# A hybrid two-block transformer forward on one core: attention of the second block reordered, row scales moved, output projection by channel pairs

## The chip, the core and the metric

The kernel runs on one core of one Trainium2 chip. The metric is the device time of one execution in microseconds (us), as the median of runs. TensorE (PE) multiplies, VectorE (DVE) and ScalarE (ACT) do elementwise work, GpSimd (POOL) a little of it, SyncE (SP) issues the loads of the weights.

## What is computed

The first block (short convolution, stick-breaking attention, RWKV-7, spatial gating, a gated FFN) is touched only where it shares a helper. The second block works on 256 positions by 1024 channels in fp32 and has two layers; cut to what matters:

```python
def second_block(x, mem, ...):
    h = x
    for l in range(2):
        if l == 1:
            kv = rmsnorm(h, kv_norm) @ w_kv
            k_shared, v_shared = rmsnorm(k heads, k_norm), v heads      # 4 kv heads of 64
        proj = rmsnorm(h, norm_mix[l]) @ w_in[l]
        main, mq = proj[..., :768], proj[..., 768:]
        if l == 0:
            main_out = pool_mixer(main, pool_w[l], pool_scale[l])       # windowed means, 4 groups of 192
        else:
            q = rmsnorm(main as 12 heads, q_norm)
            main_out = swa_sink_attention(q, k_shared, v_shared, sinks) # window 128, ALiBi slopes, a sink per head
        mkv = rmsnorm(mem, mem_norm[l]) @ w_mem_kv[l]                   # 256 memory positions, 4 heads
        mem_out = memory_attention(rmsnorm(mq heads), rmsnorm(mk heads), mv)   # plain softmax
        h = h + concat([main_out, mem_out]) @ w_out[l]
        h = h + relu(rmsnorm(h, norm_mlp[l]) @ w_up[l]) ** 2 @ w_down[l]
```

`rmsnorm` divides by the root of the mean square plus 1e-6 and multiplies by a gain.

## The kernel before

All activations lie transposed, channels on partitions: x is 8 tiles of 128 channels by 256 positions. Weights stream through three slots as panels of 16 tiles of 128x128 (1 MB). SP loads a panel into `raw`; ACT rounds it to fp32r (`whi`, L1108), DVE takes the remainder (`wlo`, L1556). Activations are split in the same way into `xh` and `xl`. Each tile is three matmuls of 256 columns (`tile3`, L540 to L546): hi by hi, hi by lo, lo by hi; a panel has 48.

One list `W` (L309 to L364) orders all steps, and each engine walks it and runs its own handler of each step, in that order. Steps on one engine are so strictly serial; semaphores join the engines. `split_to(p + 3)` in `panel` copies the weights of the panel two ahead. `PAN["mkv0"]` and so on are the panels: per layer 2 of `mkv` (memory keys and values), then in layer 0 one `in0q` (queries) and four narrow `in0m` (pool input), in layer 1 two `kv` and four `in1` (queries of memory and of the 12 window heads), then four `wout` and 32 of the FFN.

- `norm_stat(n)` (L581, steps `root`) sums squares over channels with a matmul of ones. `root` makes 1/sqrt by a logarithm and an exponential on ACT and one Newton step on DVE (`newton`, L1563). `sums` has POOL add the squares of x that ACT made (`squares`, L1117).
- `hn(i)` (L921, L1456, L1952) normalises heads: square on ACT, 128x128 block matmul into bank M1, root on ACT, Newton and product on DVE, all on 128x512. There are eight: `mk` and `mq` of both layers, `ks`, three of `qs`. The panels of queries are scaled by `rstd` on DVE (`read`, L1668) ahead of it.
- `score_m(l)`: memory scores of four heads in banks D0 to D3, row maxima on DVE, exponentials with row sums on ACT (`pm`), reciprocal and product of `pm` on DVE. `turn_p` transposes `pm` on PE, ACT copies it to `ptm`, `pv_m` multiplies by the values. `score_s(g)`, `exp_s(g)`, `soft_s(g)` do the same for groups of four window heads (`ss`), with distance times slope added; `pv_s(j)` transposes and multiplies two heads.
- `panel(wout)`: panel i gives output channels of tiles 2i and 2i+1 in bank Di, over all eight tiles of `xh`; DVE adds the bank to x (L1638). ACT squares that pair between the panels (`square`, L1121). After the fourth panel `parts(n)` makes xh on ACT (L1174) and xl on DVE (L1623) for the FFN, whose first panel (`first_panel`, L557) takes them pair by pair. `ffn(f)` (L872) waits for all banks G0, G1, M0, D0 to D3 to be free, then goes panel, `norm_stat`, panel, and so on. Its weights are scaled by the norm only after the product (L1914), so the statistic may come after the first panel.
- `warm(n, bank)` (L570) issues n bf16 matmuls whose result nobody reads.

## Time and profile before

| | |
|---|---|
| median of 3 runs | 1127.92 us (1126.67 to 1131.44) |
| profiled execution, its own time | 1134.23 us |
| its span, first to last instruction | 1132.4 us |
| mean granted TensorE clock | 0.985 |
| PE busy | 1069.4 us, 94% |
| DVE, ACT, POOL busy | 711.1, 549.3, 95.2 us |

Times in rows are us from the start of the span. A matmul's row gives some 0.28 us from issue to result, while the next one starts 0.11 to 0.12 after it: starts tell the pace, not durations. Busy time counts the union of these, so the time between starts counts as busy.

### The profile page before, as it was taken

Reading aid. Unit: us, or ns where it says so; the run is one execution under the profiler, and the core shown is the slowest. Engines: PE = TensorE matmul, PEld = TensorE weight load, DVE = VectorE, ACT = ScalarE, POOL = GpSimd, SP = SyncE. Lnnn points to the kernel's source line nnn. Section 1 sums busy time; section 2 is a strip of 40 time slices with the busy share of each in tenths; the row PEclk is TensorE's granted clock in tenths of the full one; section 3 lists DMA queues with packets and bytes.
Section 4 is the critical chain, followed back from the end, with each engine's and each line's share of the span. In section 5 each row is a group of like instructions: output and inputs, shape, how many; then the busy total and the mean of one; then the engine's idle time right before and its main releaser. Section 6 shows DMA issues by size and latency. Waiting matters only on the chain.

```text
span 1132.4 us, 20562 instructions
## 1 busy us (share of the span) xinstructions
PE 1069.4 (94%) x8570; PEld 1004.8 (89%) x8570; DVE 711.1 (63%) x857; ACT 549.3 (49%) x709; POOL 95.2 (8%) x64
## 2 busy tenths in 40 slices
...
GB/s 239 200 136 149 75 112 112 78 111 149 107 212 76 181 192 203 169 213 177 96 73 112 149 187 205 168 204 168 205 165 113 38 42 146 203 206 168 203 174 50
DMA packets 24804, 168.77 MB, mean 149 GB/s; under 512 B 2753, under 2 KB 3137, under 8 KB 5154
## 3 DMA queue, kind: packets, MB, share of 16 engines
...
q14 instruction: 15, 0.12, 0.0%
...
## 4 chain that ended last, share of the span: by engine, by line
PE 72%; DVE 15%; ACT 7%; issue 3%; POOL 2%; DMA 1%; SPq 0%; ACTq 0%; DVEq 0%; POOLq 0%
PE G L544 11%; PE G L545 11%; PE G L546 11%; PE D L544 8%; PE D L546 8%; PE D L545 8%; DVE wlo L1556 4%; ACT whi L1108 2%; PE M L545 2%; PE M L546 2%; PE M L544 2%; PE D L740 1%; DVE cv L1900 1%; PE M L726 1%; PE M L744 1%
## 5 line engine op out<-in xcount | busy, mean ns | idle before, releaser
L1556 DVE TENSOR_TENSOR wlo<-raw,whi 128x2048 fp32r<-128x2048 f32 (+1 forms) x156 | 360.4, 2314 | 150.3 <-ACT whi L1108 150.2
L544 PE MATMUL G<-xh,whi 128*128 128x256 f32 (+1 forms) x1264 | 362.3, 287 | 11.7 <-DVE xl L1578 5.5
L545 PE MATMUL G<-xl,whi 128*128 128x256 f32 (+1 forms) x1264 | 353.8, 280 | 0.0
L546 PE MATMUL G<-xh,wlo 128*128 128x256 f32 (+1 forms) x1264 | 353.6, 280 | 0.0
L1108 ACT ACTIVATE whi<-raw 128x2048 fp32r<-128x2048 f32 (+1 forms) x156 | 295.5, 1897 | 80.6 <-PE D L546 80.2
L544 PEld LDWEIGHTS G<-xh,whi 128*128 128x128 f32 (+1 forms) x1264 | 238.8, 189 | 20.9 <-issue 8.3
L545 PEld LDWEIGHTS G<-xl,whi 128*128 128x128 f32 (+1 forms) x1264 | 238.3, 189 | 1.8 <-issue 1.5
L546 PEld LDWEIGHTS G<-xh,wlo 128*128 128x128 f32 (+1 forms) x1264 | 237.6, 188 | 0.0
L544 PE MATMUL D<-hh,whi 128*128 128x256 f32 x688 | 193.1, 281 | 2.8 <-DVE wlo L1556 1.7
L545 PE MATMUL D<-hl,whi 128*128 128x256 f32 x688 | 192.7, 280 | 0.0
L546 PE MATMUL D<-hh,wlo 128*128 128x256 f32 x688 | 192.7, 280 | 0.0
L544 PEld LDWEIGHTS D<-hh,whi 128*128 128x128 f32 x688 | 130.3, 189 | 3.4 <-DVE wlo L1556 1.9
L545 PEld LDWEIGHTS D<-hl,whi 128*128 128x128 f32 x688 | 130.3, 189 | 0.0
L546 PEld LDWEIGHTS D<-hh,wlo 128*128 128x128 f32 x688 | 129.3, 188 | 0.0
L1405 ACT ACTIVATE hid<-rel 128x512 f32<-128x512 f32 x32 | 20.2, 632 | 135.4 <-DVE rel L1914 135.4
L496 POOL TENSOR_TENSOR wk<-wk 128x512 f32<-128x512 f32 x12 | 22.4, 1863 | 546.7 <-ACT wk L1139 546.4
L544 PE MATMUL D<-xh,whi 128*128 128x256 f32 x192 | 54.4, 283 | 0.8 <-DVE xl L1861 0.8
L545 PE MATMUL D<-xl,whi 128*128 128x256 f32 x192 | 53.6, 279 | 0.0
L546 PE MATMUL D<-xh,wlo 128*128 128x256 f32 x192 | 53.5, 279 | 0.0
L1917 DVE TENSOR_TENSOR hl<-hid,hh 128x512 fp32r<-128x512 f32 x32 | 22.2, 693 | 40.6 <-ACT hh L1408 40.6
L544 PE MATMUL M<-xh,whi 128*128 128x256 f32 x160 | 45.0, 281 | 0.0
L545 PE MATMUL M<-xl,whi 128*128 128x256 f32 x160 | 45.0, 281 | 0.0
...
## 6 DMA issues: line engine op xcount, KB each, us to landing
...
```

Source lines behind the costliest of these rows:

```text
L496: own(tt(buf[:, 0:2, :], buf[:, 0:2, :], buf[:, 2 * i:2 * i + 2, :], ALU.add))
L544: mm(out, w_h, hi, start=start, stop=False, skip_group_check=skip)
L545: mm(out, w_h, lo, start=False, stop=False, skip_group_check=skip)
L546: return mm(out, w_l, hi, start=False, stop=stop, skip_group_check=skip)
L726: ins = mm(M[g][:, m // 2, (m % 2) * P:(m % 2 + 1) * P], mnt[:, 4 * g + m, :], mx[:, 4 * g + m, :])
L740: ins = mm(DB[2 + g][:, m // 2, (m % 2) * P:(m % 2 + 1) * P], mt1[:, 4 * g + m, :], mxt[:, 4 * g + m, :])
L744: ins = mm(M[g][:, m // 2, (m % 2) * P:(m % 2 + 1) * P], mxt[:, 4 * g + m, :], mt1[:, 4 * g + m, :])
L1108: signal(fn(whi[:, pan.slot, 0:w], raw[:, pan.slot, 0:w], ACT.Copy), "w_hi")
L1405: fn(hid[:, js % 3, :, :], rel[:, js % 3, :, :], ACT.Square)
L1556: signal(tt(wlo[:, pan.slot, 0:w], raw[:, pan.slot, 0:w], f32(whi[:, pan.slot, 0:w]), SUB), "w_lo")
L1900: ins = stt(cv[:, u, s_, :], upad[:, u, s_, sh:sh + T], w, cv[:, u, s_, :], MUL, ADD)
L1917: signal(tt(hl[:, js % 3, :, :], hid[:, js % 3, :, :], f32(hh[:, js % 3, :, :]), SUB), f"hid{f}")
```

## The change

It has several parts, all in the second block but the last.

- **Query rows at the scores.** The queries are no longer normalised. ACT copies a panel's product to `mq` or `qs` and squares it (`rows`). `sum_m` and `sum_s` sum the squares of a head over its 64 channels with positions on partitions (four matmuls of 2 columns); DVE adds the epsilon (scaled by the mean square of x, from two matmuls of one column in `norm_stat(3)` and `(5)`), ACT and DVE make the root on [128, 8]. The factor enters as the scale of the exponential (`score_m`) or in the sum with the distances (`score_s`, two pieces for each head, distances unscaled, slopes as the scale of the exponential). The gains of q and k go into the keys. Five of eight `hn` fall away, and the swapped keys: the window heads are stored in another order (`HEAD_AT`).
- **Division in the transposes.** The reciprocal of the row sums no longer multiplies `pm` and `ss`. ACT writes it into diagonal matrices (`soft_m`, `soft_s`), and a plain fp32 matmul by these replaces each transpose (`turn_p`, `turn_s`). In layer 1 `turn_p` uses banks M0 and M1 in turns.
- **Output projection by channel pairs.** Panel i of `wout` now holds two input tiles by all eight output tiles, and is added into four banks at once (`out_pair`); the order of input pairs is `PAIRS`. x is added from the banks after the fourth panel, inside DVE's `parts` (`add_pair`). All squares come after it. `pool_mm` is cut in four steps.
- **Order.** `W` puts `hn` ahead of the next panel, splits query panels in halves (`begin`) with sums between them, and puts `pool_mm`, `turn_s` and `pv_s` between panels of `wout`. `mem_norm(1)` goes between `wout0`'s panels.
- **Warm-ups.** All of the second block's go: 11, 36, 6, 7 in layer 0 and 14, 14, 12, 8, 7 in layer 1.
- **newton** has three operations in place of four, in all its uses.

```diff
+PAIRS = {"wout0": (3, 2, 1, 0), "wout1": (3, 0, 1, 2)}
...
+    ACC = [G[0], G[1], M[0], M[1]]
...
-    W += [("panel", PAN["mkv0"] + 1), ("panel", PAN["in0q"]), ("hn", 0), ("turn_mv", 0), ("root", 3),
-          ("read", PAN["in0q"]), ("panel", PAN["in0m"]), ("hn", 1), ("mem_norm", 1), ("panel", PAN["in0m"] + 1),
-          ("score_m", 0), ("panel", PAN["in0m"] + 2), ("pool", 3), ("turn_p", 0), ("panel", PAN["in0m"] + 3),
-          ("pool", 2), ("pv_m", 0), ("pool", 1), ("pool", 0), ("pool_mm",)]
-    W += [("panel", PAN["wout0"] + i) for i in range(4)]
+    W += [("panel", PAN["mkv0"] + 1), ("hn", 0), ("panel", PAN["in0q"]), ("turn_mv", 0), ("root", 3),
+          ("begin", PAN["in0m"]), ("sum_m", 0), ("panel", PAN["in0m"]), ("score_m", 0),
+          ("panel", PAN["in0m"] + 1), ("pool", 3), ("soft_m", 0),
+          ("panel", PAN["in0m"] + 2), ("turn_p", 0), ("pool", 2), ("panel", PAN["in0m"] + 3), ("pv_m", 0),
+          ("pool", 1), ("pool", 0), ("pool_mm", 3), ("pool_mm", 2)]
+    W += [("panel", PAN["wout0"]), ("pool_mm", 1), ("panel", PAN["wout0"] + 1), ("pool_mm", 0), ("mem_norm", 1),
+          ("panel", PAN["wout0"] + 2), ("panel", PAN["wout0"] + 3)]
     W += [("parts", 4), ("sums", 4), ("ffn", 1), ("parts", 5), ("sums", 5)]
-    W += [("panel", PAN["mkv1"]), ("panel", PAN["mkv1"] + 1), ("root", 5),
-          ("panel", PAN["kv"]), ("parts5b",), ("panel", PAN["kv"] + 1), ("hn", 2), ("turn_mv", 1),
-          ("panel", PAN["in1"]), ("hn", 3), ("swap_k",), ("turn_v",), ("panel", PAN["in1"] + 1), ("hn", 4),
-          ("panel", PAN["in1"] + 2), ("hn", 5), ("score_m", 1), ("panel", PAN["in1"] + 3), ("hn", 6), ("turn_p", 1),
-          ("hn", 7), ("score_s", 0), ("exp_s", 0), ("score_s", 1), ("soft_s", 0), ("pv_m", 1), ("exp_s", 1),
-          ("score_s", 2), ("soft_s", 1), ("pv_s", 0), ("pv_s", 1), ("exp_s", 2), ("pv_s", 2), ("pv_s", 3),
-          ("soft_s", 2), ("pv_s", 4), ("pv_s", 5)]
-    W += [("panel", PAN["wout1"] + i) for i in range(4)] + [("parts", 6), ("sums", 6), ("ffn", 2), ("store",)]
+    W += [("panel", PAN["mkv1"]), ("panel", PAN["mkv1"] + 1), ("root", 5), ("panel", PAN["kv"]), ("parts5b",), ("hn", 1),
+          ("panel", PAN["kv"] + 1), ("turn_mv", 1), ("hn", 2), ("panel", PAN["in1"]), ("turn_v",),
+          ("begin", PAN["in1"] + 1), ("sum_m", 1), ("panel", PAN["in1"] + 1), ("score_m", 1),
+          ("begin", PAN["in1"] + 2), ("sum_s", 0), ("panel", PAN["in1"] + 2), ("soft_m", 1), ("score_s", 0),
+          ("begin", PAN["in1"] + 3), ("sum_s", 1), ("exp_s", 0), ("panel", PAN["in1"] + 3), ("turn_p", 1), ("soft_s", 0),
+          ("score_s", 1), ("pv_m", 1), ("turn_s", 0), ("sum_s", 2), ("exp_s", 1), ("pv_s", 0), ("score_s", 2),
+          ("panel", PAN["wout1"]), ("soft_s", 1), ("exp_s", 2), ("turn_s", 1), ("pv_s", 1), ("soft_s", 2),
+          ("panel", PAN["wout1"] + 1), ("turn_s", 2), ("pv_s", 2), ("panel", PAN["wout1"] + 2),
+          ("panel", PAN["wout1"] + 3)]
+    W += [("parts", 6), ("sums", 6), ("ffn", 2), ("store",)]
...
+            if n in (3, 5):
+                free("D3")
+                for b in range(2):
+                    ins = mm(DB[3][:, 0, b:b + 1], wk2[:, 0, b * P:(b + 1) * P], ones[:, 0:1])
+                freed["D3"] = ("q_add", n - 2)
...
-            if i == 0 and name in ("wo", "wout0"):
-                warm(8 if name == "wo" else 6, "M0" if name == "wo" else "M1")
+            if i == 0 and name == "wo":
+                warm(8, "M0")
...
+        def out_pair(name, i, pan):
+
+            if i == 0:
+                for bank in ("G0", "G1", "M0", "M1"):
+                    free(bank)
+            pe.wait_ge(S("xl"), XLN[name] - 3 + i)
+            for at, pr in enumerate(PAIRS[name]):
+                for n in (2 * pr, 2 * pr + 1):
+                    for q in range(2):
+                        k = 2 * PAIRS[name][i] + q
+                        ins = tile3(ACC[pr][:, n % 2, :], pan, 2 * n + q, P, xh[:, k, :], xl[:, k, :],
+                                    i == 0 and n % 2 == 0 and q == 0, i == 3 and q == 1, skip=True)
+                if i == 3 and at < 3:
+                    ins.then_inc(S("res_pair"), 1)
+                freed[("G0", "G1", "M0", "M1")[pr]] = ("x_ready", 4 * RESN[name] + at + 1)
+            ins.then_inc(S("pe_panel"), 1)
...
-                    if nu == 1 and isinstance(pan.p, int) and pan.p == p0:
-                        warm(7, "M1")
...
+        two = cst[:, CC["bones"]:CC["bones"] + 65:64]
+
+        def sums_of(out, sem):
+
+            for b in range(2):
+                for j in range(2):
+                    ins = mm(out[:, 4 * b + 2 * j:4 * b + 2 * j + 2], hsq[:, j, b * P:(b + 1) * P], two)
+            ins.then_inc(S(sem), 1)
+
+        def sum_m(l):
+            projected(pe, *(("in0q", 0), ("in1", 0))[l])
+            free("M1")
+            sums_of(M[1][:, 0, :], "hn_ss")
+            freed["M1"] = ("q_add", 2 * l + 2)
+
+        def sum_s(g):
+            projected(pe, "in1", g + 1)
+            free("D0")
+            sums_of(flat(DB[0])[:, 3 * P:], "hn_ss")
...
-            pm = (pm0, pm1)[l]
-            if l == 0:
-                warm(36, "M0")
+            pm, dgm = ((pm0, dgm0), (pm1, dgm1))[l]
             for h in range(4):
-                free(f"D{h}")
-                pe.wait_ge(S("sm_p"), 4 * l + h + 1)
+                bank = f"D{h}" if l == 0 else f"M{h % 2}"
+                out = DB[h] if l == 0 else M[h % 2]
+                free(bank)
+                pe.wait_ge(S("diag"), 4 * l + h + 1)
                 for mt in range(2):
                     for tt in range(2):
-                        ins = nc.tensor.transpose(DB[h][:, mt, tt * P:(tt + 1) * P],
-                                                  pm[:, 2 * h + tt, mt * P:(mt + 1) * P], ident)
-                ins.then_inc(S("sm_t"), 1)
-                freed[f"D{h}"] = ("sm_pt", 4 * l + h + 1)
+                        ins = mm(out[:, mt, tt * P:(tt + 1) * P], pm[:, 2 * h + tt, mt * P:(mt + 1) * P],
+                                 dgm[:, 2 * h + tt, :])
+                ins.then_inc(S("turned"), 1)
+                freed[bank] = ("copied", 4 * l + h + 1)
...
+        def turn_s(g):
+
+            for p in range(4 * g, 4 * g + 4):
+                bank = ("G0", "G1")[p % 2] if g == 0 else ("D0", "D1")[p % 2]
+                out = flat(G[p % 2] if g == 0 else DB[p % 2])
+                free(bank)
+                pe.wait_ge(S("diag"), p + 9)
                 for i in range(3):
-                    ins = nc.tensor.transpose(flat(DB[b])[:, i * P:(i + 1) * P], ss[:, h, i * P:(i + 1) * P], ident)
-                ins.then_inc(S("ws_t"), 1)
-                freed[f"D{b}"] = ("ws_pt", h + 1)
-            bank = ("D2", "D3", "M1")[j // 2]
-            B = (DB[2], DB[3], M[1])[j // 2]
-            if j % 2 == 0:
-                free(bank)
+                    ins = mm(out[:, i * P:(i + 1) * P], ss[:, p, i * P:(i + 1) * P],
+                             dg[:, g % 2, p % 4 + (4 if i else 0), :])
+                ins.then_inc(S("turned"), 1)
+                freed[bank] = ("copied", p + 9)
...
-            for i in range(3 if n in NORM_AFTER.values() else 0, 4):
+            for i in range(4):
...
-            act.wait_ge(S("pe_panel"), pan)
+            pairs = {4: PAIRS["wout0"], 6: PAIRS["wout1"]}.get(n)
             act.wait_ge(S("xl"), b)
             for i in range(4):
+                act.wait_ge(S("pe_panel"), pan - 3 + i if pairs else pan)
                 act.wait_ge(S("x_ready"), 4 * (n - 1) + i + 1)
-                for k in (2 * i, 2 * i + 1):
+                pr = pairs[i] if pairs else i
+                for k in (2 * pr, 2 * pr + 1):
                     ins = fn(xh[:, k, :], x[:, k, :], ACT.Copy, scale=pcol(gain, g0 + k))
                 signal(ins, "xh")
...
+        def rows(p):
+
+            name, i = WHAT[p]
+            k = ROOT_AT[(name, i)]
+            dst = mq[:, :, :] if i == 0 else qs[:, 2 * i - 2:2 * i, :]
+            act.wait_ge(S("pe_panel"), p + 1)
+            fn(dst, G[gbank[p]][:, :, :], ACT.Copy)
+            act.wait_ge(S("hn_ss"), (1, 4, 5, 6, 7)[k])
+            signal(fn(hsq[:], G[gbank[p]][:, :, :], ACT.Square), "g_act")
...
+        def soft_m(l):
+            act.wait_ge(S("den"), l + 1)
+            for h in range(4):
+                for a in (2 * h, 2 * h + 1):
+                    ins = fn((dgm0, dgm1)[l][:, a, :], c("ident"), ACT.Copy, scale=hmax[:, 0, a:a + 1])
+                signal(ins, "diag")
...
-            own(tt(tmp, y, y, MUL))
-            ins = stt(tmp, a, n * bias, tmp, ADD, MUL)
+            ins = stt(tmp, a, n * bias, y, ADD, MUL)
             if read is None:
                 own(ins)
             else:
                 signal(ins, read[0])
                 dve.wait_ge(S(read[0]), read[1])
-            own(ts(tmp, tmp, -0.5 / n, 1.5, MUL, ADD))
-            own(tt(y, y, tmp, MUL))
+            own(stt(tmp, tmp, -0.5 / n, y, MUL, MUL))
+            own(stt(y, tmp, 1.5, y, ADD, MUL))
...
+            pairs = {4: PAIRS["wout0"], 6: PAIRS["wout1"]}.get(n, (0, 1, 2, 3))
             for i in range(4):
+                if n in (4, 6):
+                    add_pair(n, i)
                 dve.wait_ge(S("x_ready"), 4 * (n - 1) + i + 1)
                 dve.wait_ge(S("xh"), b + i + 1)
-                for k in (2 * i, 2 * i + 1):
+                for k in (2 * pairs[i], 2 * pairs[i] + 1):
                     ins = stt(xl[:, k, :], x[:, k, :], pcol(gain, g0 + k), f32(xh[:, k, :]), MUL, SUB)
                 signal(ins, "xl")
+
+        def add_pair(n, i):
+
+            name = {4: "wout0", 6: "wout1"}[n]
+            pr = PAIRS[name][i]
+            if i < 3:
+                dve.wait_ge(S("res_pair"), 3 * (n // 6) + i + 1)
+            else:
+                dve.wait_ge(S("pe_panel"), PAN[name] + 4)
+            prs = slice(2 * pr, 2 * pr + 2)
+            signal(tt(x[:, prs, :], x[:, prs, :], ACC[pr][:, :, :], ADD), "x_ready")
...
+            row_newton(2 + g, lo)
+            per = par[:, PC["islope"] + 4 * g:PC["islope"] + 4 * g + 4].unsqueeze(1).broadcast_to([P, 2, 4])
+            own(tt(by_block(qt, lo), by_block(qt, lo), per, MUL))
+            for p in range(4 * g, 4 * g + 4):
+                dve.wait_ge(S("scored"), p + 9)
+                for b, (at, end) in enumerate(((0, P), (P, 3 * P))):
+                    a = lo + 4 * b + p % 4
+                    ins = stt(ss[:, p, at:end], flat(DB[p % 4])[:, at:end], qt[:, a:a + 1],
+                              cst[:, CC["dist"] + at:CC["dist"] + end], MUL, ADD)
+                signal(ins, "ws_read")
```

## Rows read from the trace of the kernel before

**Rows 1.** The page, part 1: busy us of each engine, share of the span, instructions.

```profile
PE 1069.4 (94%) x8570; PEld 1004.8 (89%) x8570; DVE 711.1 (63%) x857; ACT 549.3 (49%) x709; POOL 95.2 (8%) x64
```

**Rows 2.** Stretches: length; busy us (count) of PE, PEld, DVE, ACT, POOL; clock; DMA.

```profile
546.90:643.20 96.30, 88.39 (x632) 74.45 (x632) 67.09 (x89) 44.40 (x69) 40.11 (x30) 0.96 0.32 107
830.50:952.80 122.30, 110.43 (x809) 92.76 (x810) 89.44 (x155) 67.04 (x141) 7.90 (x4) 0.94 0.30 104
```

**Rows 3.** The same stretches, warm-up matmuls alone (L575).

```profile
546.90:643.20 96.30, 14.16 (x60) 5.70 (x60) 0.96 0.32 107
830.50:952.80 122.30, 12.73 (x55) 4.97 (x55) 0.94 0.30 104
```

**Rows 4.** Timeline of PE: start us, us, line, operation, out<-in, count.

```profile
167.29 2.05 PE L740 MATMUL D<-mxt,mt 128*128 128x128 f32 x16
...
554.34 1.13 PE L927 MATMUL M<-hsq,cst 128*128 128x512 f32 x2
...
637.60 0.47 PE L544 MATMUL G<-xh,whi 128*128 128x256 f32 x1
...
643.25 0.59 PE L586 MATMUL M<-wk,cst 128*128 128x256 f32 x2
...
876.65 1.91 PE L970 MATMUL D<-cst,pm 128*128 128x128 f32 x16
```

**Rows 5.** Stretches of a `score_m` and of a `score_s` group, columns as in rows 2.

```profile
863.80:865.90 2.10, 2.10 (x18) 1.66 (x17) 1.93 (x3) 1.32 (x2) 0.00 (x0) 1.00 0.27 39
892.40:894.60 2.20, 2.18 (x17) 1.87 (x18) 2.17 (x5) 2.20 (x11) 0.00 (x0) 1.00 0.03 7
```

**Rows 6.** The page, part 5: busy us, mean ns, idle before and its releaser.

```profile
L1556 DVE TENSOR_TENSOR wlo<-raw,whi 128x2048 fp32r<-128x2048 f32 (+1 forms) x156 | 360.4, 2314 | 150.3 <-ACT whi L1108 150.2
...
L1108 ACT ACTIVATE whi<-raw 128x2048 fp32r<-128x2048 f32 (+1 forms) x156 | 295.5, 1897 | 80.6 <-PE D L546 80.2
```

**Rows 7.** Timelines of DVE and ACT in layer 1's window attention.

```profile
887.41 1.94 DVE L1997 SCALAR_TENSOR_TENSOR ss<-cst,D 128x384 f32<-128x384 f32 x4
...
889.99 1.21 DVE L2005 TENSOR_REDUCE wmax<-ss 128x4 f32<-128x1024 f32 x1
...
892.09 0.40 ACT L1510 ACTIVATE ss<-ss,wmax 128x128 f32<-128x128 f32 x1
...
895.61 0.57 ACT L1494 ACTIVATE xh<-M 128x512 fp32r<-128x512 f32 x1
```

**Rows 8.** Timeline of DVE in layer 0: a Newton operation, `mwk` of `mem_norm(1)`.

```profile
542.43 0.43 DVE L1565 TENSOR_TENSOR rtmp<-rstd 128x256 f32<-128x256 f32 x1 [3.12 <-ACT rstd L1148]
...
572.41 4.60 DVE L1947 SCALAR_TENSOR_TENSOR mwk<-mem,par,mrstd 128x256 f32<-128x256 f32 x8
```

**Rows 9.** Timeline of ACT ahead of layer 0's first `hn`.

```profile
548.35 2.18 ACT L1139 ACTIVATE wk<-x 128x512 f32<-128x512 f32 x4
...
551.82 0.57 ACT L1228 ACTIVATE mv<-G 128x512 f32<-128x512 f32 x1
```

**Rows 10.** Timeline of PE about its longest wait in layer 1.

```profile
905.42 0.88 PE L1031 MATMUL D<-cst,ss 128*128 128x128 f32 x6
910.38 0.66 PE L1044 MATMUL D<-pt,vsn 128*64 128x128 f32 x2 [4.09 <-ACT pt L1521]
```

**Rows 11.** The stretch behind that wait, columns as in rows 2.

```profile
910.00:914.00 4.00, 3.59 (x19) 2.92 (x20) 0.00 (x0) 1.21 (x4) 0.00 (x0) 0.50 0.00 0
```

**Rows 12.** Timelines of DVE, ACT and POOL at the entries of FFN and `mkv1`.

```profile
944.70 0.69 DVE L1638 TENSOR_TENSOR x<-x,D 128x512 f32<-128x512 f32 x1 [1.13 <-PE D L546]
...
944.70 3.30 ACT L1174 ACTIVATE xh<-x,par 128x256 fp32r<-128x256 f32 x8 [2.95 <-PE D L546]
...
823.66 4.05 POOL L496 TENSOR_TENSOR wk<-wk 128x512 f32<-128x512 f32 x3 [182.05 <-ACT wk L1139]
827.79 2.67 POOL L497 TENSOR_TENSOR wk<-wk 128x256 f32<-128x256 f32 x1
...
948.67 1.47 POOL L496 TENSOR_TENSOR wk<-wk 128x512 f32<-128x512 f32 x1 [3.95 <-ACT wk L1139]
```

371 lines of the change are left out of this document (201 added, 170 removed).

## The prediction, made before the changed kernel was run

> **What bounds the kernel now.** I read the page first: TensorE (PE) is busy 94% of the span [rows 1], so only stretches in which it waits, runs filler or runs slowly can give time. The table by stretches shows two that the diff touches. Layer 0's (546.9 to 643.2 us, from the end of the second `mkv0` panel to the statistic matmul of the first `ffn0` panel) has 88.4 us busy in 96.3; layer 1's (830.5 to 952.8) has 110.4 in 122.3 [rows 2]. Of that busy time 14.2 and 12.7 us are warm-up matmuls, which compute nothing [rows 3]. So 22 and 24.6 us are not work. That is the ceiling. What comes of it depends on the chains of ScalarE (ACT) and VectorE (DVE) between the matmuls.
>
> **Prices.** A panel is 48 matmuls, 637.60 to 643.25: 5.65 us. The head sum `hn` costs 1.0. Sixteen transposes took 1.9 us, 0.11 each. An fp32 matmul of 128 columns is two records; sixteen records took 2.05, so 0.118 each, 0.236 a matmul [rows 4]. `score_m` takes 2.1, one `score_s` group 2.2 [rows 5]. A weight copy `whi` takes 1.9 on ACT, its remainder `wlo` 2.3 on DVE [rows 6]. In the attention four `ss` writes take 1.9 (eight smaller ones: 2.7, my estimate), the wide maximum 1.2 (1.9 with the narrow one), eight exponentials with sums 892.09 to 895.61: 3.5 [rows 7]. A diagonal (128x128 scaled copy on ACT) is not in the trace: it costs between nothing (under another instruction's end) and 0.4 us, the duration of an exponential of that size [rows 7]; I take 0.3, as eight exponentials of mixed size with their reads go at 0.44.
>
> **Work added and removed on PE.** The 68 transposes (16 in each layer for the memory heads, 36 for the window heads) become matmuls against a diagonal: 68 x 0.126 = +8.6 us. Five `hn` (-5.0) become five `sum_m`/`sum_s` of 8 records with 2 columns: at most 8 x 0.118 = 0.9 each, at least a third of that; I take 0.9 (+4.5), since the weights change at each record. Two statistics get 2 one-column matmuls: +0.4 each. The warm-ups go (-26.9). `newton` has three operations in place of four, 0.33 us less [rows 8]; that is on the path at the norms 0, 1 and 2, where PE waits for `xl`: -1.0, of which 0.3 is counted in layer 0 below. The key swap, the products of `pm` and `ss` and most of the 128x512 Newton steps leave DVE; DVE was not on the path there except as named below. The input transfers keep their order; nothing is issued anew on SP's queue.
>
> **Layer 0.** `hn(0)` now stands ahead of panel `in0q`, and PE waits in it for the square of `mk`. ACT's order ahead of that is unchanged: squares at 548.35, copy of `mv` at 551.82 [rows 9], then a square of 0.6, all 0.3 earlier for the shorter Newton. So `hn(0)` starts at 552.6 and PE idles 5.7 us. Behind it stands `in0q`, which needed only `xl` before. After a wait of 4.09 us PE ran at 0.50 of its clock through 910 to 914 [rows 10, 11], the 1.2 GHz level; 4.3 us at half rate lose 2.1, which I charge after every idle stretch over 2 us (ends: 0 and 2.3). The work from there to the end of `wout0` is the old 88.2 (96.3 less the entry of 8.1, next paragraph), less 6.9 idle, 12.5 warm-up, 1.0 for `hn(1)`, some 2 us lost to low clock, plus 0.9 + 0.4 + 2.0: 69. `turn_p` waits 0.4 for its first diagonal. End of `wout0`: 546.9 + 5.7 + 2.1 + 69 + 0.4 = 624, before 635.1. Eleven microseconds gained so far.
>
> **The entry of the FFN.** Before, it took 944.7 to 952.8, 8.1 us: the last residual add, 0.7, seven warm-ups, one panel; ACT's xh of all eight tiles took 3.3 us and DVE's xl ran just behind them, both ahead of the matmuls [rows 12]. After, every panel of `wout` adds to all of x, and x is complete only in the last. DVE's `parts` then goes pair by pair: add, wait for ACT's two xh tiles, two xl tiles, next add. One round is 0.7 + 0.9 + 0.9 and the hand-overs, 2.6 us, where PE needs a pair each 1.4. And `ffn` frees all banks before its first matmul, so it waits for the fourth add: 3 x 2.6 + 0.7 = 8.5 us after DVE gets there. The last xh comes at +9.5; only then do the squares start, all four, and GpSimd (POOL) adds them: 6.2 us from the last xh with POOL's adds at 1.47 each, 8.0 as before layer 1's norm, where POOL's adds began at 823.66, 1.2 after the last xh, and ended at 830.46 with DVE writing beside them [rows 12]. The statistic matmul so comes 15.7 to 17.5 after DVE starts `parts`. Before, three of the four squares were done between the panels.
>
> Layer 0: `mem_norm(1)` has moved between the `wout0` panels. DVE's xl of pair 0 is done at 614.5, then 3.3 us of `mwk` (4.6 before, beside POOL [rows 8]), ACT 1.9, DVE 2.3 for `ml`, two `wlo`: `parts` starts at 626.5, after PE's 624. Fourth add 635, statistic 642.2 to 644: 643, against 643.2 before. **Layer 0 gives nothing** (ends -3 and +2).
>
> **Layer 1.** Work to the end of `in1`'s last panel: six panels 33.9, two `hn` 2.0, two turns 0.9, statistic 0.8, three sums 2.7, `score_m`, `score_s`: 44.6. Waits: `hn(1)` 1.3 behind `parts5b`'s copies, `hn(2)` 1.2 behind `mvn`, `sum_s(0)` 1.5 for bank D0, which ACT frees after head 0's exponentials. That ends at 879. Then:
> - `turn_p` has two banks. Heads 2 and 3 need ACT's copies of 0 and 1, which are queued behind `exp_s(0)`, `whi` and the reads of `in1`. On DVE a `wlo` ends at 873.4 (its `whi` follows `score_m`'s exponentials on ACT), then come the reciprocal 0.2, small Newton 0.8, `ss` 2.7, maxima 1.9, small operations 0.6: 879.6. ACT then has the roots 0.5, `exp_s(0)` 3.8, `whi` 1.9, the two reads of `in1` 1.2 and the copy 0.6: 887.7. PE waits 7.
> - Work 14.8 and 2.1 for the clock: 904.6; `wout1`'s first panel waits for xl of group 0, 905.4, and ends 911.1.
> - Group 1's reciprocals stand behind `score_s(2)` and a `wlo` on DVE (913.7): first diagonal 914.8, a wait of 3.7. Its third head waits for ACT, which has eight diagonals and `exp_s(2)` ahead: 920.8. Turn, product, clock: 927.1.
> - Panel, turn, product, two panels: 949.7. Before, `wout1` ended at 944.7 [rows 12].
> - `wlo` for the FFN's second panel at 948.2, fourth add 956.7, panel with low clock 964.5; statistic from POOL 963.9 to 965.7. I take 965.
>
> **Layer 1 loses 12.2 us** (ends +3, with no clock loss and the waits halved, and +17).
>
> **Sum.** -0.7 + 0 + 12.2 = +11.5. The profiled execution took 1134.2 us (span 1132.4), 6.3 over the median of the runs, 1127.9. After: 1145.7 in a profile; by the runs' median **1139 us**.
>
> **Rivals.**
> - *The entry is hidden* (faster). If add, xh and xl of one pair kept within the quarter panel of 1.4 us, and the squares came in time, the statistic would follow `wout`'s end by 5.65: layer 0 at 629.7 (-13.5), layer 1 at 955.4 (+2.6), with -0.7 together -11.6: 1116. The point from which it decides is a round of 1.4 us; the rows speak for 2.6. Chance 0.14.
> - *The clock holds and the waits are shorter* (no change). Layer 1's matmuls in the transposes' place keep the clock at 2.4 GHz (4.2 us), ACT and DVE save half of the 11 us in `turn_p` and `turn_s(1)`, of which some 2 come back at the entry: +12.2 - 4.2 - 3.5, layer 0 -2: +2, 1130. Against: the waits are in program order, whatever the clock. Chance 0.25.
> - *The change doesn't replace the filler*: the clock falls at each of the short waits too (seven in place of four), 1145 and up. Chance 0.04, on top of the forecast's 0.57.
>
> In the trace PE's clock was low after the 4.09 us wait, but transposes stood just ahead of that wait too [rows 10], and no row separates the two causes. The Trainium skill says (TensorE: Matmul & The Clock Gate, Part 4: PE-mode transpose) that a transpose doesn't count as busy for the clock gate. By that rule the second rival's first part would hold and 4.2 us come off my sum, 1135; by the row it stands at 1139.
>
> **How the numbers follow.** A measurement here tells about 0.5% (5.6 us) from no change. The forecast and the third rival lie above 1133.6: slower 0.61; same 0.25; faster 0.14. The range takes in the second rival, the ends of both layers and most of the way to the first: 1121 to 1146.
>
> **What would show it.** In the changed profile: PE idle of 5 to 6 us ahead of the first `hn` (7 us ahead of `turn_p`'s third head, 3 to 4 twice in `turn_s(1)`); between `wout`'s last matmul and the first of the FFN about 7 us in layer 1 and 11 in layer 0; the statistic matmul 15 us and more after the first pair's add; half clock in the first 4 us of those FFN panels. I am wrong if the adds follow one another within 1.5 us, or if the last `in1` panel ends before 875.

## The result and the profile after

The changed kernel took 1142.94 us (median of 4 runs, 1139.7 to 1143.07) against 1127.3 (4 runs, 1118.95 to 1131.44): a ratio of 1.013, interval 1.008 to 1.018. That is 15.6 us slower, more than the forecast's 11.5. The time is 3.9 us over the number and within the range.

| | before | after |
|---|---|---|
| profiled execution, its own time | 1134.23 us | 1143.06 us |
| span | 1132.4 us | 1140.8 us |
| mean granted TensorE clock | 0.985 | 0.970 |
| PE busy | 1069.4 us, 94% | 1052.6 us, 92% |
| DVE, ACT, POOL busy | 711.1, 549.3, 95.2 us | 678.1, 560.8, 92.4 us |

First the two stretches of [rows 2], cut at the same landmarks (end of the second `mkv0` panel to the first statistic of the FFN; end of the second `mkv1` panel to the next). Columns are as there.

```profile
546.20:647.85 101.65, 81.14 (x599) 74.82 (x598) 57.17 (x74) 46.34 (x78) 38.64 (x30) 0.90 0.29 102
835.20:967.80 132.60, 108.64 (x835) 102.29 (x835) 69.38 (x123) 76.20 (x177) 6.51 (x4) 0.88 0.28 96
```

PE's busy time fell from 88.39 to 81.14 and from 110.43 to 108.64, 9.0 us together, where the filler alone was 26.9: the diagonal matmuls (8.6 by the forecast) and matmuls at half clock took most of the rest of its place. PE's idle time rose from 7.9 to 20.5 and from 11.9 to 24.0. The clock went from 0.96 and 0.94 to 0.90 and 0.88, and both stretches are longer. Next PE's waits from 500 us on: what was waited for, us in total, times, longest.

```profile
PE G L566 <- DVE x L1739: 18.5, 2, 11.0
PE M L970 <- ACT hsq L1541: 7.5, 3, 5.5
PE D L1088 <- ACT pt L1618: 4.2, 1, 4.2
PE M L1031 <- ACT ptm L1574: 4.0, 1, 4.0
PE D L1031 <- ACT dgm L1568: 2.8, 1, 2.8
PE M L566 <- DVE xl L1676: 2.5, 1, 2.5
PE M L608 <- POOL wk L519: 1.8, 2, 1.2
PE D L1088 <- ACT dg L1607: 1.7, 1, 1.7
PE D L979 <- ACT pm L1561: 1.4, 1, 1.4
```

The first line is the wait for the fourth residual add at the two FFNs (11.0 and 7.5). The second is the first `hn`, 5.5 of it. The rest are `turn_p`, `turn_s(1)`, xl ahead of `wout1`, POOL's sum ahead of the statistics, and bank D0 ahead of `sum_s(0)`, which ACT frees. Last, stretches of PE alone (length, busy, count, clock): each wait and what follows it.

```profile
546.50:551.90 5.40, 0.00 (x0) 0.92 0.00 0
551.90:557.90 6.00, 5.97 (x22) 0.50 0.36 130
871.40:873.00 1.60, 1.60 (x10) 0.66 0.00 0
873.00:877.00 4.00, 4.00 (x20) 0.50 0.00 0
920.00:924.10 4.10, 0.00 (x0) 0.88 0.35 148
924.10:928.00 3.90, 3.84 (x20) 0.50 0.02 4
951.50:959.00 7.50, 0.03 (x2) 0.66 0.40 140
959.00:963.00 4.00, 4.00 (x19) 0.50 0.01 4
```

PE comes back from each at 0.50, the 1.2 GHz level, or falls to it within 0.5 us, and stays there for 3 to 7 us: 20 matmuls in 4 us where it else does 35. Eight waits have such a tail, 38 us at half rate in all, 19 us lost on paper (the expectation of e1 put them at 34 and 17); the forecast charged four. The tail that begins at 871.9 follows a wait of only 1.4 us.

**Why the two profiles differ by only 8.8 us.** By their landmarks the layers are 5.3 and 10.4 us longer (table below), 15.7 together, which agrees with the medians (15.6). The profiled execution gave 6.6 back in the last FFN, whose code is the same. There the matmuls follow each other faster: stretches of 20 us in steady panels (the counts take in two at the edges), the first FFN of before's second block, then after's first and last (counts behind the busy time).

```profile
700.00:720.00 20.00, 20.00 (x172) 20.00 (x172) 10.52 (x8) 8.60 (x8) 0.00 (x0) 1.00 0.59 203
...
700.00:720.00 20.00, 20.00 (x172) 20.00 (x172) 10.74 (x8) 9.75 (x8) 0.00 (x0) 1.00 0.52 179
1000.00:1020.00 20.00, 20.00 (x178) 20.00 (x178) 11.29 (x8) 8.52 (x8) 0.00 (x0) 1.00 0.59 200
```

By the starts of single matmuls that is 118 and 113 ns each, both at a granted clock of 1.00. It needed runs of its own (below). Until then: a profile's total is no measure of an edit here, the two layers' stretches are. In us, from the traces:

| kernel | layer 0: to `wout0`'s end | to the statistic | layer 1: to `wout1`'s end | to the statistic | sum less before |
|---|---|---|---|---|---|
| before | 88.2 | 7.9 | 125.6 | 8.1 | 0 |
| after | 81.5 | 20.0 | 127.9 | 16.3 | +15.7 |
| e1_fill | 77.0 | 28.4 | 123.8 | 21.3 | +20.6 |
| e2_adds | 78.4 | 14.9 | 127.3 | 11.2 | +2.0 |
| e3_hn0 | 77.9 | 20.0 | 128.0 | 16.3 | +12.2 |
| e4_order | 80.7 | 20.0 | 120.8 | 16.3 | +7.9 |
| e5_best | 75.8 | 13.6 | 119.3 | 9.4 | -11.8 |
| e8_nofill | 86.2 | 9.2 | 125.2 | 9.3 | +0.1 |
| e9_best2 | 75.8 | 14.9 | 115.5 | 10.0 | -13.7 |
| e10_best3 | 74.9 | 12.1 | 115.7 | 8.8 | -18.4 |
| e12_best4 | 75.0 | 10.8 | 115.9 | 8.8 | -19.5 |

(Layer 0 starts at the end of the second `mkv0` panel, layer 1 at the start of the first `mkv1` panel; the last column is from unrounded values. Each row is one execution, and the paces of the panels within a stretch move it by up to 0.9 us. Six traces have layer 0 as in after up to `wout0`'s end: 80.7 to 81.5 in the four in which the clock fell behind `turn_p`'s wait, 78.4 and 78.9 in the two in which it didn't. Layer 1 up to `wout1` took 127.3 to 128.0 in six. Low clock behind the statistic is not in the table: it cost 2.6 us in e9_best2 and 1.6 in e2_adds.) The change's attention is shorter than before in layer 0, and its entries into the FFN eat that and more.

### The profile page after: what moved, and what is told of

Its sections match the earlier page's. It is cut to its first block, busy times and chain, and to the rows that moved or that the text cites. A ratio compares the mean times of both kernels' runs of the same rounds, so it can differ in the third digit from the quotient of the medians.

```text
span 1140.8 us, 20533 instructions
## 1 busy us (share of the span) xinstructions
PE 1052.6 (92%) x8556; PEld 1010.3 (89%) x8561; DVE 678.1 (59%) x802; ACT 560.8 (49%) x754; POOL 92.4 (8%) x64
## 4 chain that ended last, share of the span: by engine, by line
PE 72%; DVE 13%; ACT 10%; issue 3%; POOL 1%; DMA 1%; POOLq 0%; SPq 0%; ACTq 0%; DVEq 0%
PE G L566 12%; PE G L567 11%; PE G L568 11%; PE D L566 7%; PE D L567 7%; PE D L568 7%; DVE wlo L1655 4%; ACT whi L1164 3%; PE M L566 2%; PE M L567 2%; PE M L568 2%; PE D L787 1%; DVE cv L2013 1%; PE M L773 1%; ACT xh L1229 1%
## 5 line engine op out<-in xcount | busy, mean ns | idle before, releaser
L566 PE MATMUL G<-xh,whi 128*128 128x256 f32 (+1 forms) x1328 | 382.5, 288 | 28.2 <-DVE x L1739 18.5
L567 PE MATMUL G<-xl,whi 128*128 128x256 f32 (+1 forms) x1328 | 374.4, 282 | 0.0
L568 PE MATMUL G<-xh,wlo 128*128 128x256 f32 (+1 forms) x1328 | 373.9, 282 | 0.0
L566 PEld LDWEIGHTS G<-xh,whi 128*128 128x128 f32 (+1 forms) x1328 | 255.2, 192 | 36.4 <-DVE x L1739 18.9
L568 PEld LDWEIGHTS G<-xh,wlo 128*128 128x128 f32 (+1 forms) x1328 | 253.7, 191 | 0.0
L566 PE MATMUL M<-xh,whi 128*128 128x256 f32 x224 | 63.5, 283 | 2.5 <-DVE xl L1676 2.5
L567 PE MATMUL M<-xl,whi 128*128 128x256 f32 x224 | 62.8, 280 | 0.0
L568 PE MATMUL M<-xh,wlo 128*128 128x256 f32 x224 | 62.8, 280 | 0.0
L518 POOL TENSOR_TENSOR wk<-wk 128x512 f32<-128x512 f32 x12 | 15.6, 1301 | 568.5 <-ACT wk L1192 567.9
L566 PEld LDWEIGHTS M<-xh,whi 128*128 128x128 f32 x224 | 42.9, 191 | 4.1 <-issue 4.1
L2013 DVE SCALAR_TENSOR_TENSOR cv<-upad,par,cv 128x256 f32<-128x256 f32 x88 | 38.7, 481 | 9.0 <-ACT cv L1449 6.9
```

Source lines behind the costliest of these rows:

```text
L518: own(tt(buf[:, 0:2, :], buf[:, 0:2, :], buf[:, 2 * i:2 * i + 2, :], ALU.add))
L566: mm(out, w_h, hi, start=start, stop=False, skip_group_check=skip)
L567: mm(out, w_h, lo, start=False, stop=False, skip_group_check=skip)
L568: return mm(out, w_l, hi, start=False, stop=stop, skip_group_check=skip)
L2013: ins = stt(cv[:, u, s_, :], upad[:, u, s_, sh:sh + T], w, cv[:, u, s_, :], MUL, ADD)
```

## The experiments

Ratios are to the kernel before on the same chip.

### e1_fill: filler back into the waits

```diff
+            if i == 0:
+                warm(20, "D0")                    # in hn(i), ahead of its wait
+                warm(44 if p0 == PAN["ffn0"] else 29, "D0")   # ffn, ahead of the first panel
+                if (l, h) == (1, 2):
+                    warm(15, "D1")                # turn_p; the same in four more places
```

> The changed kernel with filler matmuls (128x512, bf16, nobody reads the result) put back ahead of eight of PE's waits, each lot somewhat shorter than its wait: 20 ahead of hn(0), 9 and 15 in turn_p, 4 in sum_s(0), 9 ahead of wout1's first panel, 6 and 15 in turn_s(1), 44 and 29 at the entries of the two FFNs. All waits stay in the order of the program. Theory (the clock): in the changed kernel's trace PE runs at a granted clock of 0.50 for 3 to 6 us behind each of eight waits of 1.4 us and more, 34 us in all, which loses 17; 4 of them lie in the first panels of the FFNs, where the statistic comes later anyway. With filler these stretches run at 1.00, some of the time is lost again to chains of ScalarE and VectorE that don't get faster: 5 to 13 us off, 9 likeliest, so 1134. Rival (the waits alone): the low clock lies where PE would wait soon after anyway, so nothing comes off: 1141 to 1144. Third: the filler is too long somewhere and delays work: over 1144.

Measured: 1148.11 us, ratio 1.0163 (1.0108 to 1.0218), no better than after. The sum hides two parts. At the entries I had put the filler behind the waits for the banks, so PE waited for the fourth add first and ran the filler then: the third and fifth columns of the table grew by 8.4 and 5.0. That is a fault of the experiment. Up to `wout`'s end the filler stood ahead of the waits, except at `wout1`, where 2.9 us of wait and the low clock behind it stayed. There both layers got shorter, by 4.5 and 4.1 us. The clock there, first after, then with filler:

```profile
551.90:557.90 6.00, 5.97 (x22) 0.50 0.36 130
...
551.30:557.30 6.00, 6.00 (x51) 1.00 0.37 131
```

So the low clock is real, and filler of the right length removes it. In layer 0 that is worth 3.7 to 4.5 us against the four traces with both tails, which lose 4.7 on paper: nearly all of it (against the two without `turn_p`'s tail, 1.4 and 1.9). In layer 1 it is worth 3.5 to 4.2 us, where the tails that went lose about 8 on paper: there the next wait takes half back. `sum_s(0)`'s tail shows how. In after it takes 6.8 us, and PE then waits 4.0 for `turn_p`'s third head; where it takes 3.4 us (e2, e3, e11, e13) PE waits 5.5, and where there is none (e7) 6.0.

### e2_adds: four adds, then the xl

```diff
-            for i in range(4):
-                if n in (4, 6):
+            if n in (4, 6):
+                for i in range(4):
                     add_pair(n, i)
+            for i in range(4):
```

> The changed kernel, with one change in VectorE's parts(4) and parts(6): all four residual adds stand ahead of the four pairs of xl, instead of add, xl, add, xl. Theory (the serial round of 2.6 us holds the entry): the fourth add comes 3 x 0.7 + 0.7 after the first begins instead of 8.5, xl then follows ScalarE's xh at 0.82 a pair; PE's first FFN matmul and the statistic each come about 5 us earlier in both layers: 10 us off, 1133. Rival (the entry is bound by the squares and POOL's adds only): PE starts earlier, but the statistic moves by under 2 us in each layer: 1139 to 1143. Second rival (by my forecast for layer 0, where VectorE came late): layer 0 is bound by what stands ahead of parts on VectorE, so only the 2.6 us rounds go and that is the same 5.

Measured: 1130.71 us, ratio 0.999 (0.9952 to 1.0028). From `wout`'s end to the statistic: 20.0 to 14.9 and 16.3 to 11.2, 5.1 us each, as the theory said. DVE's rows, first after (a round from one add to the next is 2.6), then with this edit:

```profile
630.41 0.68 DVE L1739 TENSOR_TENSOR x<-x,M 128x512 f32<-128x512 f32 x1
632.21 0.88 DVE L1727 SCALAR_TENSOR_TENSOR xl<-x,par,xh 128x256 fp32r<-128x256 f32 x2 [1.12 <-ACT xh L1229]
633.01 0.68 DVE L1739 TENSOR_TENSOR x<-x,M 128x512 f32<-128x512 f32 x1
...
935.46 0.68 DVE L1740 TENSOR_TENSOR x<-x,M 128x512 f32<-128x512 f32 x1
936.06 1.28 DVE L1740 TENSOR_TENSOR x<-x,G 128x512 f32<-128x512 f32 x2
937.25 0.68 DVE L1740 TENSOR_TENSOR x<-x,M 128x512 f32<-128x512 f32 x1
```

The four adds take 2.5 us instead of 8.4. By the stretches this one edit gives back two thirds of the loss. The first rival, that the squares and POOL bind, falls. The second stands: it gave the same 5 us, and in layer 0 the adds still start 2.5 us after `wout0`'s end, behind two `wlo`.

### e3_hn0: the first head sum behind the panel again

```diff
-        def hn(i):
+        def hn(i, late=False):
+            if i == 0 and not late:
+                return
...
+            if l == 0:
+                hn(0, True)      # first in turn_mv, behind panel in0q
```

> The changed kernel with PE's part of hn(0) behind panel in0q again, as before; ScalarE's and VectorE's order stays. Theory (as the trace of after reads): the wait of 5.5 us ahead of hn(0) goes and with it the 6 us at half clock; the end of wout0 comes 7 to 8 us earlier, and the chain behind it (xl of the pool, mem_norm(1), two wlo, parts) starts from PE and moves along: 6 to 8 us off, 1136. Rival (my forecast's step for layer 0: VectorE's work between the wout0 panels sets the start of parts, not PE): PE only waits longer at the entry, the statistic moves by under 2 us: 1141 to 1143.

Measured: 1143.13 us, ratio 1.0086 (1.0057 to 1.0114). Layer 0 became 3.6 us shorter by its trace, half of what I expected. The size depends on what it is compared with: the clock falls behind `turn_p`'s wait of 2.8 in some executions (its 32 matmuls take 5.4 us) and not in others (3.8). It fell in this trace too, so against the four others in which it fell the gain is 2.8 to 3.6; against the two in which it didn't, 0.5 and 1.0. The wait of 5.5 did go, but this came in its place:

```profile
551.84 0.36 PE L566 MATMUL G<-xh,whi 128*128 128x256 f32 x1 [0.95 <-DVE xl L1731]
557.70 1.02 PE L972 MATMUL M<-hsq,cst 128*128 128x512 f32 x2
560.89 0.70 PE L608 MATMUL M<-wk,cst 128*128 128x256 f32 x2 [1.73 <-DVE ht L1668]
```

The panel waits for xl, and the statistic waits until DVE has read the head sums out of M1. Behind that wait the clock is low again: the next half panel takes 4.58 us, not 2.96. So the 5.5 us wait had been hiding chains that now bind: 0.95 and 1.73 us of wait and a tail of 3.4 us stand in its place.

### e4_order: exponentials behind the copies

```diff
-  ("sum_s", 1), ("exp_s", 0), ("panel", PAN["in1"] + 3), ("turn_p", 1), ("soft_s", 0),
+  ("sum_s", 1), ("panel", PAN["in1"] + 3), ("turn_p", 1), ("exp_s", 0), ("soft_s", 0),
-  ("score_s", 2), ("panel", PAN["wout1"]), ("soft_s", 1), ("exp_s", 2), ("turn_s", 1),
+  ("soft_s", 1), ("score_s", 2), ("panel", PAN["wout1"]), ("turn_s", 1), ("exp_s", 2),
```

> The changed kernel with three steps moved in the list of layer 1: exp_s(0) behind turn_p(1), exp_s(2) behind turn_s(1), soft_s(1) ahead of score_s(2). Theory (the waits of 4.0 us in turn_p and 1.7 and 4.2 in turn_s(1) are the order on ScalarE and VectorE, not their speed): ScalarE copies at once, these three waits shrink to under 1 us each and two stretches at half clock go with them; the exponentials come later, which costs up to 2 us ahead of turn_s(0) or turn_s(2): 7 to 11 us off, 1134. Rival (ScalarE's total work in the attention is the bound): as much comes back as waits for the diagonals: under 3 us off, 1140 to 1143.

Measured: 1134.56 us, ratio 1.0014 (0.9987 to 1.0041). Layer 1 is 7.1 us shorter up to `wout1`'s end, layer 0 as before the edit. PE's waits in layer 1's attention:

```profile
PE M L1031 <- ACT ptm L1574: 2.4, 1, 2.4
PE G L1088 <- ACT dg L1607: 2.1, 1, 2.1
PE D L1088 <- ACT pt L1618: 1.8, 1, 1.8
```

The waits of 4.0, 1.7 and 4.2 became 2.4, 0 and 1.8, and the exponentials came back as a new wait of 2.1 for the diagonals of group 0. The order was the larger part (the theory had the three waits under 1 us each); what remains is not taken apart.

### e5_best: all of these, and three more

On top of the three, `pv_s(0)` stands ahead of `exp_s(1)`, `soft_m(0)` ahead of the second `in0m` panel, and

```diff
-            if n == 0 or n >= 3:
+            if n in (0, 3, 5):      # norms 4 and 6: eight matmuls with ones, no adds on POOL
```

> All of the three order edits together and three more on the changed kernel. Together: four adds first (as in the run of that alone), exp_s(0), exp_s(2) and soft_s(1) moved, PE's hn(0) behind panel in0q. More: pv_s(0) ahead of exp_s(1), so that xl for wout1's first panel doesn't stand behind the exponentials (wait of 2.5 us in the trace of after); soft_m(0) ahead of panel in0m's second, so that the reciprocal doesn't stand behind a wlo and a read on VectorE (wait of 2.8 us in turn_p); and the squares for norms 4 and 6 summed by eight matmuls with ones on PE, in place of four adds on GpSimd and one matmul (wait of 3.1 us ahead of the statistic; costs PE 1.3). Theory (each wait is an order or a hand-over of its own, and each under 1 us of work later): by the stretches of the traces after is 15.7 us slower than before; adds first give 10.0 of that back, the order in layer 1 7.1, hn(0) 3.6, and the three new ones 3, 4 and 3: 30 us off the changed kernel, 15 faster than before, a ratio of 0.987. Rival (they share one slack: once PE is earlier, ScalarE and VectorE are late everywhere): half of that, a ratio of 1.000.

Measured: 1126.76 us, ratio 1.0015 (0.9987 to 1.0044); the stretches say 11.8 us less than before. Part of the gap is the sum on PE: 16 records at 0.22 each take 3.3 us where one matmul took 0.65, and they stand behind the point where my stretches end. Up to the second FFN panel it is 6 us faster than before. The theory's 0.987 lies outside the interval, and by the time its rival (1.000) holds. The time doesn't show those 6, and I can't say why; the pace (below) moves one execution by more.

### e8_nofill: the kernel before without most of its filler

```diff
-            if i == 6:
-                warm(14, "M0")      # and four more places; layer 1's 14, 12 and 8 stay
```

> The kernel before, with only the five lots of filler of the second block taken out (11 behind turn_mv, 36 ahead of turn_p, 6 ahead of wout0, 14 ahead of hn(6), 7 at the entries of the FFNs), as the change takes them out. Theory (clock): the waits under the filler stay, and behind those of more than 1.4 us PE runs at half clock for 3 to 6 us; two or three such places in layer 0 and one or two in layer 1 lose 2 each: 4 to 10 us slower than before, a ratio of 1.004 to 1.009. Rival (my sum for the change, where the filler's 26.9 us came off and the waits were counted apart): the filler itself is on the path at some places, and taking it out gives as much as the clock costs: a ratio of 0.997 to 1.003.

Measured: 1132.12 us, ratio 1.0073 (1.0032 to 1.0114), but both layers together are as long as before in the trace (the last column is +0.1). The expectation calls these all of the second block's filler, but 34 of the 115 matmuls stayed, in layer 1's window attention (first line, matmuls of `lvl` alone). Waits came in the place of the others:

```profile
830.00:952.80 122.80, 7.86 (x34) 3.08 (x34) 0.00 (x0) 0.94 0.29 103
...
PE D L962 <- ACT pm L1475: 8.8, 1, 8.8
PE G L544 <- DVE xl L1615: 5.4, 3, 2.1
PE M L923 <- ACT hsq L1453: 5.1, 2, 3.9
```

The clock was 0.50 behind the longest. The time lies in the theory's range, the stretches in the rival's; they disagree by some 8 us, so neither is shown. What is shown is that the 19.0 us of filler taken out were not on the path: nothing came off without them. The other 7.9 were not tried.

### e9_best2: the sum back on POOL, a wlo later

```diff
-                split_to(p + 3)
+                split_to(p + (2 if name in PAIRS and i == 3 else 3))
```

> The combination of before (four adds first, exp_s(0), exp_s(2), soft_s(1), pv_s(0), soft_m(0) moved, PE's hn(0) behind in0q) with two differences. GpSimd sums the squares again, since the eight matmuls took 3.3 us on PE in both layers where one took 0.65. And VectorE's wlo of the FFN's second panel stands behind the xl of the entry instead of ahead of the adds (2.3 us on VectorE, and the adds waited for it in both layers). By the stretches up to the second FFN panel the last combination was 4.2 and 2.0 us faster than before in the two layers. Theory: 2 us more in each layer from the sum on GpSimd, 2.2 and 1.5 from the wlo: 14 us faster than before, a ratio of 0.988. Rival (the statistic's chain is next: last xh, four squares, four adds on GpSimd with VectorE's wlo beside them): only the matmuls' 2 us come back in each layer: 0.991. Second rival (gains in the stretches don't reach the total): 1.000, as in the last combination.

Measured: 1118.0 us, ratio 0.9855 (0.9798 to 0.9913), faster than both kernels, so gains in the stretches do reach the total. But 4.0 us of wait for POOL were left in layer 0, and this is why:

```profile
626.70 8.38 POOL L518 TENSOR_TENSOR wk<-wk 128x512 f32<-128x512 f32 x3 [22.42 <-ACT wk L1196]
635.16 0.72 POOL L519 TENSOR_TENSOR wk<-wk 128x256 f32<-128x256 f32 x1
```

The same three adds took 4.01 in after, at 640.97, where DVE was idle beside most of them. Here two `wlo` run on DVE from 627.04 to 632.62, one of them in 3.12 us instead of 2.28. Behind the wait of 4.0 the clock was 0.50 for 5.5 us.

### e10_best3: the sum on DVE

```diff
+            split_to(PAN["wout0" if n == 4 else "wout1"] + 6)
+            for i in range(1, 4):
+                dve.wait_ge(S("sq"), 4 * n + i + 1)
+                own(tt(wk2[:, 0:2, :], wk2[:, 0:2, :], wk2[:, 2 * i:2 * i + 2, :], ADD))
+            signal(tt(wk2[:, 0, :], wk2[:, 0, :], wk2[:, 1, :], ADD), "sq_sum")
```

> The last combination with one difference: the squares for norms 4 and 6 are summed by VectorE, between its first and second wlo of the FFN, not by GpSimd. In that combination's trace PE waits 4.0 and 2.3 us ahead of the statistic, and GpSimd's three wide adds take 8.4 us in layer 0, beside VectorE's two wlo, where they took 4.0 in the changed kernel with VectorE idle. VectorE's own adds of this size take 0.7 each. Theory (the two engines slow each other): the sum is ready when PE's panel ends, both waits go, 6 us off: a ratio of 0.980 to before, against 0.9855. Rival (VectorE is then late with the wlo of the first down panel): PE waits there instead, 0.985.

Measured: 1112.8 us, ratio 0.9811 (0.9755 to 0.9866). The entries are 2.8 and 1.2 us shorter by the traces; by the ratios the gain over e9 is within the error. The rival, that the next `wlo` comes late, doesn't show: from the statistic to layer 1 the trace has 175.7 us, after 175.8 at the same pace. DVE's three wide adds take 2.1 us in all:

```profile
637.14 2.13 DVE L1743 TENSOR_TENSOR wk<-wk 128x512 f32<-128x512 f32 x3
639.31 0.42 DVE L1744 TENSOR_TENSOR wk<-wk 128x256 f32<-128x256 f32 x1
```

The Trainium skill says (GPSIMD Engine Reference, 1. Specifications) that GpSimd shares its SBUF interfaces with VectorE and contends with VectorE instructions that have two SBUF inputs. `wlo` is one, and 8.38 against 4.01 agrees.

### e12_best4: with filler in six of its waits

```diff
+            if n == 3:
+                warm(6, "D0")
+            if f == 1:
+                warm(13, "D0")     # ahead of the waits for the banks; four more
```

> The kernel of the other run of this call with filler ahead of six of its remaining waits (1.4 to 3.7 us): 6 matmuls of 128x512 in bf16 ahead of the statistic of norm 3, 13 ahead of the first FFN's entry, 4 ahead of sum_s(0), 6 in turn_p, 7 in turn_s(0), 6 in turn_s(1). Theory (behind each wait of 1.4 us or more PE runs at half clock for 3 to 6 us, which the trace of the combination shows behind each): 1.5 to 2 us come off at each of the six, of which a part is lost to later waits: 6 us faster than the kernel without it, 0.975. Rival (filler that is a little too long, or delays that only move): the same as without, within 2 us.

Measured: 1111.59 us, ratio 0.9782 (0.9715 to 0.9849), within error of the one without, and of the 0.975 expected. By the stretches, 1.1 us less, the rival holds. PE in layer 0's first FFN panel, without and with filler:

```profile
632.80:636.80 4.00, 4.00 (x19) 0.50 0.22 90
...
630.20:634.00 3.80, 3.80 (x33) 1.00 0.23 97
```

The clock stayed up, the panel ended 2.8 us earlier, and the statistic came 1.2 earlier, since DVE's sum was then the last to come. In layer 1 nothing moved, and there was no low clock to win back. The expectation's premise, low clock behind each wait of 1.4 us or more, doesn't hold in this kernel. Layer 1 of e10_best3, PE alone, with two of its waits:

```profile
816.80:941.20 124.40, 109.14 (x932) 1.00 0.31 105
...
PE M L1037 <- ACT ptm L1580: 2.3, 1, 2.3
PE G L1094 <- ACT dg L1613: 2.1, 1, 2.1
```

### e7_reroll, e11_breaks, e13_breaks2: what sets the pace

```diff
+                        if f:                       # e7_reroll: one; others as told below
+                            mm(bank[:, 0, 0:1], ones, ones[:, 0:1])
                         ins = tiles_of(bank, pan, P, xh, xl, (0, 1))
```

> The changed kernel with a one-column fp32 matmul, overwritten by the next, ahead of every panel of up weights in the last two FFNs (62 places in a loop). It measures what sets the pace of a run of matmuls: in all traces so far a run without a break goes at 113 or at 118 ns a matmul of 256 columns, keeps its pace to the next break, and the same stretch has either pace in different executions. Theory A (the pace is drawn anew at each break): panels of both paces stand side by side within one FFN of this trace, and the times of the runs scatter less (under 6 us between lowest and highest). Theory B (the pace belongs to something longer, as the place of a load or a state of the chip): one pace through each FFN, the scatter stays at 10 us and more. The cost of the extra matmuls is 0.1 to 0.25 us each, 6 to 16 us: 1149 to 1159.

> One look at the pace. In the run with one one-column fp32 matmul (two records) ahead of each up panel the pace of the 96 matmuls between two breaks alternated strictly, 118, 113, 118, 113 ns, through both FFNs. Here each up panel of the first FFN of the second block has one one-column bf16 matmul (one record) ahead of it, each up panel of the second two fp32 ones (four records). Theory A (every break toggles the pace, whatever stands in it): both FFNs alternate. Theory B (the number of records counts, an even one toggles): the first holds or goes otherwise, the second alternates. Theory C (each fp32 matmul toggles, two cancel out): the second holds one pace throughout. Times: 1150 to 1165.

> A second look at the pace, on the changed kernel: ahead of each up panel of the second block's first FFN three one-column fp32 matmuls, ahead of each of the second FFN one fp32 matmul of 128 columns. One fp32 matmul of one column made the pace alternate, one in bf16 or two in fp32 left all panels at 118 ns but the first. Theory A (it is the length of the break in time that sets the next pace): other lengths give other patterns, perhaps one that holds 113. Theory B (an odd number of fp32 matmuls toggles): both FFNs alternate. Time: 1150 to 1165, no weight on it.

Measured: 1153.37 (4 runs, 1152.93 to 1155.08, ratio 1.0258), and 1154.92 and 1156.84 in one run each. Stretches of 10 us within successive blocks of 96 matmuls between two breaks, with one fp32 matmul as the break:

```profile
663.00:673.00 10.00, 10.00 (x91) 10.00 (x90) 6.95 (x5) 4.67 (x4) 0.00 (x0) 1.00 0.61 233
674.00:684.00 10.00, 10.00 (x87) 10.00 (x86) 4.65 (x5) 4.38 (x4) 0.00 (x0) 1.00 0.62 211
685.00:695.00 10.00, 10.00 (x90) 10.00 (x90) 4.70 (x5) 4.88 (x4) 0.00 (x0) 1.00 0.62 210
696.00:706.00 10.00, 10.00 (x88) 10.00 (x87) 4.58 (x5) 4.87 (x4) 0.00 (x0) 1.00 0.60 210
```

From the starts of single matmuls the blocks go 113.5, 117.8, 113.5, 117.8 ns through both FFNs without an exception. With three fp32 matmuls of one column, or with one of 128 columns, they alternate in the same way. With one in bf16, or with two in fp32, the first block of each FFN goes at 113, and all others at 117.8. So in these four FFNs an odd number of fp32 matmuls turned the pace over each time; a bf16 one or two fp32 ones left 117.8 as it was, and the one block of 113 in each FFN had 117.8 behind its break too. That rules out theories A and B of e11_breaks and speaks against A of e13_breaks2, since breaks of two lengths gave the same; the first block is what C doesn't explain. Both theories of e7_reroll were partly wrong: the pace is neither drawn at each break nor fixed by something longer, it follows from the one before. Where nothing of this kind stands between, it mostly lasts: a whole FFN of 1438 to 1582 matmuls goes at one pace, and which one differs between executions of the same code up to there. But in before's last FFN it went from 113 to 118 at 958.91, behind a pause of 0.32 us between two starts, and in e12_best4's first in the same way at 643.37 (0.25 us): such matmuls are not the only cause. At 4.4 ns a matmul that is 6.3 to 7.0 us for each FFN of the second block and 5.5 for the first block's (1246). The profiled execution of e9_best2 has 113 in all three FFNs and is its second shortest of six (1108.67); that of e12_best4 has 118 in all three and is its longest (1119.08). With the pace alternating, the four runs lay within 2.2 us, where those of before lay 12 to 20 apart; but the four of after lay within 3.4, so four runs don't show that the scatter went. What sets it at the start, and how to have 113 ns each time, was not tried.

## Why the prediction was right, and where not

Slower it is, and by what the forecast named: the entries of the FFNs cost 12.1 and 8.2 us more than before. Layer 0's attention gives 6.7 of that back, layer 1's adds 2.3. The waits named as signs came at the entries, 11.0 and 7.5 for 11 and 7. The total is nearer than its parts: layer 0 came 4.6 us later than before, for 0 forecast, and layer 1 lost 10.4 for 12.2, so a part of the errors cancels. By the steps (times of after less the shift of layer 0 where layer 1 is meant):

- **The first `hn`**: idle 5.7 forecast, 5.49 measured; low clock behind it 2.1 forecast, 3 measured in this trace (6.0 us at half rate).
- **Layer 0's attention**: end of `wout0` 624 forecast, 627.9 measured. The mis-sized term is `turn_p`'s wait: 2.8 for 0.4, and a second tail of low clock (3.4 us at half rate), which came in four of six executions of this code, so by chance in this one. The reciprocal stood on DVE behind a `wlo` that waited for ACT's exponentials; I had priced the diagonal alone.
- **The entry**: the round was 2.58 (2.6 forecast). The statistic came 17.4 after `parts` starts in both layers (15.7 to 17.5). But `parts` started at 630.4, not 626.5, since the mem_norm chain starts from PE, which was late by that much. So layer 0 lost 4.6 us where the forecast had 0, beyond its end of +2. DVE's work between the `wout0` panels does set the start of `parts` (2.5 us after `wout0`'s end), but this chain hangs on PE's last pool product, so what PE loses ahead of it isn't absorbed. e2 shows that the rounds cost 5.1 us in either layer; the late start of `parts` was not tried by itself.
- **Layer 1's waits**: third head in `turn_p` 4.0 for 7, because PE came 3 later (`in1` ended at 882.2 for 879: `sum_s(0)`'s wait of 1.4 had a tail of low clock, 3.4 us lost, that I had not charged; with a shorter tail or none the wait is 5.5 to 6.0, as told under e1) to a copy that ended its wait at 887.9, for 887.7. `turn_s(1)` 1.7 for 3.7, then released at 919.6 for 920.8. `wout1` ended at 946.9 for 949.7, the statistic came at 963.2 for 965. Layer 1 lost 10.4 for 12.2.
- **The clock**: charged behind four waits, seen behind eight, as the third rival had it; but the time stayed under its 1145, since tails overlap waits that were there anyway (layer 1 in e1: 4 us of 8; e12: 1). The first part of the second rival, that the clock holds because matmuls stand in the transposes' place, falls: PE was at 0.50 behind 4.1 us of wait in a stretch of matmuls against diagonals. The second part, half of the 11 us of waits in `turn_p` and `turn_s(1)` saved, came out in number (5.7 for 10.7) but not by its cause: the copy ended at 887.9 for 887.7. The Trainium skill's rule on transposes (TensorE: Matmul & The Clock Gate, Part 4: PE-mode transpose) isn't tested by that, since a wait alone was enough.
- **The faster rival** asked for a round of 1.4; it was 2.58.
- **The base**: the forecast went from a profile 6.3 us over the median and took 6.3 off. Before's profile had its three FFNs at 113, 118 and 118 ns, after's at 113, 118 and 113. That hid 6.6 of the 15.7 between the profiles; the error of layer 0 and this chance have opposite signs there, but not in the medians.
